# Bias rows, rotary angles and constant tables of a last block prepared in earlier stages of a three-block fp32 kernel

**Profiler page.** The page is one execution under the profiler, slowest core; times in us unless marked ns, Lnnn a source line. Parts: engine busy times, 40 slices in busy tenths (PEclk is TensorE's granted clock), DMA queues, the critical chain, the costliest instruction groups (busy, mean ns, idle before and its releaser), DMA issues.

```text
span 1708.9 us, 40074 instructions
## 1 busy us (share of the span) xinstructions
PE 1584.6 (93%) x15940; PEld 1502.1 (88%) x15940; DVE 706.3 (41%) x1545; ACT 756.7 (44%) x1268; POOL 1078.1 (63%) x548
## 2 busy tenths in 40 slices
PE   6999968889989999999999988999988999879998
PEld 6999968679868999999999875699978987669998
DVE  4332079483546333223331387543341436443300
ACT  5444436832323444454444433554434535445532
POOL 5777846472404677777778752168867863248896
PEclk9999989897997999999999998899989999889999
DMA  6454523200012444454435631045446632215452
GB/s 238 172 174 150 197 87 128 93 26 3 3 52 99 158 178 157 161 198 173 177 138 180 207 125 50 1 163 192 165 121 198 231 130 99 75 58 189 178 211 79
DMA packets 38777, 231.27 MB, mean 135 GB/s; under 512 B 4511, under 2 KB 7680, under 8 KB 17552
## 3 DMA queue, kind: packets, MB, share of 16 engines
q1 hardware_dynamic: 34560, 225.49, 37.6%
q10 hardware_dynamic: 4112, 4.31, 1.3%
HBM read 227.09 MB, written 2.62 MB: 134 GB/s over the span
## 4 chain that ended last, share of the span: by engine, by line
PE 81%; DVE 10%; issue 5%; POOL 2%; ACT 2%; DMA 0%; DVEq 0%; SPq 0%; POOLq 0%; ACTq 0%
PE PS L748 65%; DVE PS L1856 2%; POOL wlo L702 2%; PE PS L747 2%; DVE xl L1663 1%; PE PS L958 1%; PE PS L965 1%; PE PS L973 1%; PE PS L1332 1%; ACT whi L2425 1%; DVE score L2069 1%; DVE prnb L2347 1%; PE PS L997 0%; PE PS L1308 0%; PE PS L1003 0%
## 5 line engine op out<-in xcount | busy, mean ns | idle before, releaser
L702 POOL TENSOR_TENSOR wlo<-raw,whi 128x1024 fp32r<-128x1024 f32 x472 | 1026.6, 2197 | 565.4 <-ACT whi L2425 511.1
L748 PE MATMUL PS<-xh,whi 128*128 128x272 f32 (+1 forms) x2336 | 684.2, 293 | 55.0 <-POOL wlo L702 24.3
L748 PE MATMUL PS<-xl,whi 128*128 128x272 f32 (+1 forms) x2336 | 676.2, 289 | 0.0
L748 PE MATMUL PS<-xh,wlo 128*128 128x272 f32 (+1 forms) x2336 | 675.4, 289 | 0.0
L2425 ACT ACTIVATE whi<-raw 128x1024 fp32r<-128x1024 f32 x472 | 448.6, 982 | 276.4 <-PE PS L748 238.3
L748 PEld LDWEIGHTS PS<-xh,whi 128*128 128x128 f32 x2336 | 448.9, 192 | 65.7 <-issue 32.6
L748 PEld LDWEIGHTS PS<-xl,whi 128*128 128x128 f32 x2336 | 450.1, 193 | 0.3
L748 PEld LDWEIGHTS PS<-xh,wlo 128*128 128x128 f32 x2336 | 450.2, 193 | 0.0
L748 PE MATMUL PS<-hid_h,whi 128*128 128x272 f32 (+1 forms) x960 | 276.8, 288 | 16.2 <-POOL wlo L702 16.2
L748 PE MATMUL PS<-hid_h,wlo 128*128 128x272 f32 (+1 forms) x960 | 275.9, 287 | 0.0
L748 PE MATMUL PS<-hid_l,whi 128*128 128x272 f32 (+1 forms) x960 | 275.1, 287 | 0.0
(11 more groups left out here) (373 smaller groups left out, 1587.6 us busy)
## 6 DMA issues: line engine op xcount, KB each, us to landing
raw<-w_f_in_in SPq DMA_DIRECT2D x88, 1024.0 KB, 4.8
raw<-w_f_dn_in SPq DMA_DIRECT2D x64, 704.0 KB, 4.1
raw<-w_b_ff_in SPq DMA_DIRECT2D x32, 1024.0 KB, 4.8
raw<-w_rk_k_in SPq DMA_DIRECT2D x4, 1024.0 KB, 4.9
raw<-w_rk_r_in SPq DMA_DIRECT2D x4, 1024.0 KB, 4.9
raw<-w_rk_v_in SPq DMA_DIRECT2D x4, 1024.0 KB, 4.8
raw<-w_rk_o_in SPq DMA_DIRECT2D x4, 1024.0 KB, 4.9
raw<-w_at_q_in SPq DMA_DIRECT2D x4, 1024.0 KB, 4.9
```

The costliest lines, as they stand in the source:

```text
L702: nc.gpsimd.tensor_tensor(wlo[U % SPL][:, part], raw[U % RAW][:, part], whi[U % SPL][:, part].bitcast(F32), ALU.subtract).then_inc(s_lo, 1)
L748: mm(out, a, b, start=start and n == 0, stop=stop and n == 2, **kw)
```

**Starting point.**

- time, median of 3: 1705.34 us (1704.73 to 1706.39)
- the profiled execution's own time: 1710.72 us
- its span: 1708.9 us
- granted TensorE clock, mean: 0.945
- TensorE busy: 1584.6 us (93%)
- GpSimd busy: 1078.1 us (63%)
- ScalarE busy: 756.7 us (44%)
- VectorE busy: 706.3 us (41%)
- HBM traffic: 229.71 MB, 134 GB/s

**Task.**

```
def swiglu(h, w_in, w_out):
    gate, up = jnp.split(h @ w_in, 2, axis=-1)
    return (jax.nn.silu(gate) * up) @ w_out
...
    for i in range(DEPTH):
        g = norm_g[i]
        h = h + 0.5 * swiglu(rms_norm(h, g[0]), ffn_w_in[i, 0], ffn_w_out[i, 0])
        hn = rms_norm(h, g[1])
        ...                       # i = 0: rwkv7_time_mix, i = 1: dsa_attention
        h = h + 0.5 * swiglu(rms_norm(h, g[2]), ffn_w_in[i, 1], ffn_w_out[i, 1])
...
def apply_rope(x, positions):     # third block, positions is an input
    ang = positions.astype(jnp.float32)[..., None] * inv_freq
    cos = jnp.cos(ang)[:, :, None, :]
    sin = jnp.sin(ang)[:, :, None, :]
...
        bias = rel_bias[jnp.asarray(t5_causal_bucket(offs_np))].T.astype(jnp.float32)
        ...
            logits = logits + bias[None, :, None, :]
```

**Change tried.** The seven table loads (`causal` to `posi`) move from the start of f3 to the start of f2, in front of f2's weight conversions. The matmul that makes the bias rows moves from f3 to the norm of the sparse attention, and its copy out of PSUM to VectorE's work on the index keys. The store of the rows is issued ahead of the head loop of the sparse attention, and the eight loads back in turns 8 to 15 of that loop, the first behind a wait for the store. The angles are made in three pieces, in units 2, 3 and 4 of f3's input projection; the two sines stay where they were.

```diff
--- before.py
+++ after.py
@@ -828,11 +828,6 @@
 
             def swiglu(f):
                 project(f + "_in", tok[f], 0, f, norm=f)
-                if f == "f3":
-                    G = G0["f3_dn"]
-                    pe.wait_ge(s_free, G - 1)
-                    pe.wait_ge(s_bc, 112)
-                    mm(PS[0:8, bank(G) + 1, 0:384], relb[:, :], distt[:, :], start=True, stop=True).then_inc(s_bwm, 1)
                 project_down(f + "_dn", tok[f], hid_h, hid_l, T, FC,
                              lambda kk: pe.wait_ge(s_hlo, HB[f] + kk + 1))
 
@@ -1170,6 +1165,8 @@
                                 (xh[0][:, k, 0:T], xl[0][:, k, 0:T]), k == 0, k == KC - 1)
             last.then_inc(s_unit, 2)
             norm_sum("at", T)
+            pe.wait_ge(s_bc, 112)
+            mm(PS[0:8, 4, 0:384], relb[:, :], distt[:, :], start=True, stop=True).then_inc(s_bwm, 1)
 
             def at_half(name, u, mi, t0):
                 U, G = U0[name] + u, G0[name] + u
@@ -1186,6 +1183,8 @@
                 pe.wait_ge(s_free, G0["at_qi"] + u + 1)
                 if u:
                     pe.wait_ge(s_iout, 1)
+                else:
+                    pe.wait_ge(s_bw, 1)
                 pe.wait_ge(s_wt, 1)
                 for q in range(2):
                     last = mm(PS[:, 4 + 2 * u + q, 0:SEQ], rot_a[:, :], qiT[:, 2 * u + q, :], start=True, stop=True)
@@ -1677,6 +1676,23 @@
                 v.tensor_tensor(ss[:, 0:n], ss[:, 0:n], src, ALU.add).then_inc(s_ssa, 1)
                 dve.wait_ge(s_ssa, val(8 * N0[name] + tile + 1, i, per))
 
+            def angle_start():
+                dve.wait_ge(s_bc, 112)
+                dve.wait_ge(s_bst, 16)
+                step(v.tensor_copy(posf[:, :], posi[:, :]))
+                step(v.tensor_scalar(ang[:, :], posf[:, :], freq[:, 0:1], None, ALU.mult))
+
+            def angle(n):
+                turn, shift = ((0.25, math.pi / 2), (0.0, 0.0))[n]
+                step(v.tensor_scalar(posf[:, :], ang[:, :], 1 / (2 * math.pi), turn, ALU.mult, ALU.add))
+                step(v.tensor_scalar(posf[:, :], posf[:, :], MAGIC, None, ALU.add))
+                step(v.tensor_scalar(posf[:, :], posf[:, :], MAGIC, None, ALU.subtract))
+                step(v.scalar_tensor_tensor(red[:, :], posf[:, :], -C1, ang[:, :], ALU.mult, ALU.add))
+                for part in (C2, C3):
+                    step(v.scalar_tensor_tensor(red[:, :], posf[:, :], -part, red[:, :], ALU.mult, ALU.add))
+                step(v.tensor_scalar(red[:, :], red[:, :], shift, PI, ALU.add, ALU.min))
+                v.tensor_scalar(cs_b[:, n, :], red[:, :], -PI, None, ALU.max).then_inc(s_ang, 1)
+
             def swiglu(f):
                 n, name, hb = tok[f], f + "_in", HB[f]
 
@@ -1714,6 +1730,8 @@
                             second(u - 1, i)
                         if u >= 2:
                             third(u - 2, i)
+                        if f == "f3" and u in (2, 3, 4):
+                            (angle_start, lambda: angle(0), lambda: angle(1))[u - 2]()
                 turns(step, FC, 4, 4, body, 6)
                 second(FC - 1, None)
                 third(FC - 2, None)
@@ -2078,6 +2096,8 @@
             step(v.tensor_tensor(rta[0:64, 0, :], PS[0:64, 7, 0:T], cs_a[0:64, 1, :], ALU.mult))
             step(v.tensor_tensor(kiT[0:64, :], tailr[0:64, :], cs_a[0:64, 0, :], ALU.mult))
             v.tensor_tensor(kiT[0:64, :], kiT[0:64, :], rta[0:64, 0, :], ALU.add).then_inc(s_iout, 1)
+            dve.wait_ge(s_bwm, 1)
+            v.tensor_copy(biasw[:, :], PS[0:8, 4, 0:384]).then_inc(s_bw, 1)
             dve.wait_ge(s_rcm, 1)
             step.do(v.tensor_copy(rcol_a[:, 0:2, :], PS[:, 5, 0:8].rearrange("p (j c) -> p j c", c=4)))
             step.do(v.tensor_copy(rcol_a[0:META, 2, :], PS[0:META, 5, 8:12]))
@@ -2191,20 +2211,6 @@
             residual("at_o", SEQ, 2, 1, 1.0, "f3", gain["f3"], "f3")
             swiglu("f3")
 
-            dve.wait_ge(s_bc, 112)
-            step(v.tensor_copy(posf[:, :], posi[:, :]))
-            step(v.tensor_scalar(ang[:, :], posf[:, :], freq[:, 0:1], None, ALU.mult))
-            for n, (turn, shift) in enumerate(((0.25, math.pi / 2), (0.0, 0.0))):
-                step(v.tensor_scalar(posf[:, :], ang[:, :], 1 / (2 * math.pi), turn, ALU.mult, ALU.add))
-                step(v.tensor_scalar(posf[:, :], posf[:, :], MAGIC, None, ALU.add))
-                step(v.tensor_scalar(posf[:, :], posf[:, :], MAGIC, None, ALU.subtract))
-                step(v.scalar_tensor_tensor(red[:, :], posf[:, :], -C1, ang[:, :], ALU.mult, ALU.add))
-                for part in (C2, C3):
-                    step(v.scalar_tensor_tensor(red[:, :], posf[:, :], -part, red[:, :], ALU.mult, ALU.add))
-                step(v.tensor_scalar(red[:, :], red[:, :], shift, PI, ALU.add, ALU.min))
-                v.tensor_scalar(cs_b[:, n, :], red[:, :], -PI, None, ALU.max).then_inc(s_ang, 1)
-            dve.wait_ge(s_bwm, 1)
-            v.tensor_copy(biasw[:, :], PS[0:8, bank(G0["f3_dn"]) + 1, 0:384]).then_inc(s_bw, 1)
             residual("f3_dn", SEQ, 1, 2, 0.5, "b", VEC["norm_mix"], "b")
             rms("b", SEQ)
             dve.wait_ge(s_sin, 2)
@@ -2678,6 +2684,9 @@
 
 
             residual("f1_dn", T, 1, 2, "f2", "f2")
+            for dst, name in ((causal, "causal"), (rot_b, "rot_b"), (freq, "freq"), (distt, "dist"), (relb, "relb"), (spread, "spread")):
+                act.dma_start(dst[:, :], t[name]).then_inc(s_bc, 16)
+            act.dma_start(posi[:, :], t["pos"].broadcast_to([128, SEQ])).then_inc(s_bc, 16)
             swiglu_in("f2")
             residual("f2_dn", T, 1, 2, "at", "at")
             for dst, name in ((rot_a[:, :], "rot_a"), (cs_a[:, :, :], "cs_a"), (cap[:, :, :], "cap")):
@@ -2721,8 +2730,17 @@
             act.wait_ge(s_hvar, 2)
             f(hinvq[:, :], hinvq[:, :], ACT.Sqrt).then_inc(s_hroot, 1)
             hi(U0["at_o"] + 1)
+            act.wait_ge(s_bw, 1)
+            act.dma_start(t["rows"].rearrange("(p h x) -> h p x", p=128, h=8),
+                          biasw[:, :].unsqueeze(1).broadcast_to([8, 128, 384])).then_inc(s_bst, 16)
             values = bank(G0["at_o"] + 1)
+            pitch = 8 * 384 - 1
+            skewed = t["rows"][127:127 + 128 * pitch].rearrange("(p w) -> p w", w=pitch)
             for j in range(19):
+                if 8 <= j < 16:
+                    if j == 8:
+                        act.wait_ge(s_bst, 16)
+                    act.dma_start(bias[:, j - 8, :], skewed[:, (j - 8) * 384:(j - 8) * 384 + 256]).then_inc(s_bld, 16)
                 if 0 <= j - 2 < 16:
                     c = j - 2
                     w = 128 * (c % 2 + 2)
@@ -2745,19 +2763,12 @@
                         f(pra[:, j % 2, e, 0:nk], lga[:, j % 2, e, 0:nk], ACT.Exp, bias=amin[:, c:c + 1], scale=-1.0,
                           accum_out=asuma[:, c:c + 1]).then_inc(a_ex, 1)
             residual("at_o", SEQ, 2, 1, "f3", "f3", done=1)
-            act.wait_ge(a_ol, 16)
-            for dst, name in ((causal, "causal"), (rot_b, "rot_b"), (freq, "freq"), (distt, "dist"), (relb, "relb"), (spread, "spread")):
-                act.dma_start(dst[:, :], t[name]).then_inc(s_bc, 16)
-            act.dma_start(posi[:, :], t["pos"].broadcast_to([128, SEQ])).then_inc(s_bc, 16)
             swiglu_in("f3")
 
 
             for n in range(2):
                 act.wait_ge(s_ang, n + 1)
                 f(cs_b[:, n, :], cs_b[:, n, :], ACT.Sin).then_inc(s_sin, 1)
-            act.wait_ge(s_bw, 1)
-            act.dma_start(t["rows"].rearrange("(p h x) -> h p x", p=128, h=8),
-                          biasw[:, :].unsqueeze(1).broadcast_to([8, 128, 384])).then_inc(s_bst, 16)
             residual("f3_dn", SEQ, 1, 2, "b", "b")
 
             def latent(g):
@@ -2774,11 +2785,6 @@
 
             hi(U0["b_cq"] + 1)
             root("b", SEQ)
-            act.wait_ge(s_bst, 16)
-            pitch = 8 * 384 - 1
-            skewed = t["rows"][127:127 + 128 * pitch].rearrange("(p w) -> p w", w=pitch)
-            for hd in range(8):
-                act.dma_start(bias[:, hd, :], skewed[:, hd * 384:hd * 384 + 256]).then_inc(s_bld, 16)
             hi(U0["b_cq"] + 2)
             latent(0)
             hi(U0["b_ckv"])
```

**Estimate beforehand.** Where the change acts, the tensor engine was taken as the limit as long as split weights reach it. The terms -14.8 - 2.1 + 2.0 + 2.0 + 0.5 - 0.8 gave -13.2, so 1692.1 us; expected range 1687 to 1699 us.

**Outcome.** The kernel needs nearly the same time, 0.29% less.

| | before | changed |
|---|---|---|
| time, median of 20 | 1703.99 us | 1698.15 us |
| ratio, 95% interval | | 0.9971 (0.996 to 0.9981) |
| profiled execution's own time | 1710.72 us | 1698.05 us |
| its span | 1708.9 us | 1695.9 us |
| granted TensorE clock, mean | 0.945 | 0.953 |

Two of the 20 executions of the changed kernel were slow, 2068.73 and 2998.34 us; the median includes them, the ratio and its interval leave them out. The change makes the kernel 0.29% faster, 4.9 us by the ratio. The forecast was 13.2 us, so the direction was right, the time lies inside the range (near its upper end), and the size was 2.7 times the measured one.

The account below looks back on a forecast made before the run.

Parts of the forecast that it names:

- The down projection freed of angles and store: f3's down projection: without angles, copy and store its stretch falls from 84.0 to 68.7 us; -14.8 after at most 0.5 back.
- Angles in the third input projection fall into idle vector time: f3's input projection: the angles made there use time in which VectorE is idle, so they cost 0.
- The eight issues in the head loop: Sparse attention: ScalarE gets eight more issues of about 0.45 us each, 3.6 us, of which 2.0 us are charged.
- the strongest way to a slower kernel: Store not landed at the eighth head pair stops the attention over 10 us, weights stay late: about 1710 us; slower 0.03.
- Tables moved, not removed: Table loads: the stall before f3's input projection goes, -2.1 us, and one as late comes before f2, +2.0 us.
- The copy: Copy of the bias rows, moved onto the busy vector engine: costs 0.5 us.
- the small matmul: Matmul that makes the bias rows, moved from f3 into idle time: saves 0.8 us.

**Why the forecast had the direction and missed the size.**

**What was measured, and its main cause.** The change saves 4.9 us of 1704 (ratio 0.9971, 0.996 to 0.9981). Its gain lies in one stage, the third SwiGLU layer, f3: 212.3 us before from its norm to the norm of the next stage, 197.6 us after, 14.7 us less. Its down projection no longer has the stall of 7.39 us behind the angle chain, nor the one of 4.64 us that came while the store of the bias rows was on its way, nor the stretches at a granted clock of 0.50 (the 1.2 GHz level) behind them. The larger part came with the bias rows and tables: with the angles alone put back into the changed kernel f3 took 200.0 us, so 12.3 us of the 14.7 stay. Two steps of the forecast failed, and they are the main reason why the gain was 4.9 us and not 13.2. The angles in their new place were priced at nothing and cost 4.6 us in f3. The reading back of the rows in the attention's head loop was priced at 2.0 us, for the issues, which held up next to nothing, while a wait that had no term in the sum cost 5.0 us. Both costs can be taken out again, and with both out the kernel took 1683.21 us, ratio 0.9898 (0.987 to 0.9926), a gain of 17.4 us and so more than the forecast.

**The down projection freed of angles and store, -14.8 us: the right mechanism, sized a little low.** The stretch of 84.0 us had been priced by the pace of f2's down projection, 70.0 us for 545 matmuls. Scaled by count (551) and by width (256 of 272 tokens) that makes 66.6 us and not the 68.7 of the forecast. The changed kernel runs at 121 ns for a matmul, 66.8 us for 551 of them. With the two costs just named taken out, f3 took 191.2 us, 21.1 us under the kernel before, where the forecast's terms for this stage (14.8, the stall at its start of 2.1, the matmul of 0.8) make 17.7. That error runs the other way and hid a part of the two misses, so that the time still fell inside the range is in part luck. The two causes in this stretch do not add either, which the forecast did not need to know. With the angles alone moved, the kernel gained nothing (ratio 1.0001, 0.9978 to 1.0025): the store, issued 3.7 us instead of 12.2 us behind the first matmul of the down projection, kept ScalarE waiting 11.15 us for weights and TensorE 7.53 us, more than the 4.64 us before.

**"Angles in the third input projection fall into idle vector time: 0": wrong, 4.6 us.** VectorE is indeed idle most of that stage. What was not seen is that the operations would meet GpSimd's. Two multiply-adds with both inputs in SBUF, 0.89 us together between the projections, where GpSimd stood idle, took 5.04 us beside GpSimd's subtractions, each about as long as one of these (2.50 us). VectorE's next step of the layer's gate then came late, ScalarE's weight conversions are queued behind it, and TensorE stalled 2.96 and 1.58 us, with a granted clock of 0.78 in the 6 us around the first. With one of the two inputs in PSUM instead, the pair took 0.89 us while GpSimd ran, f3 fell from 197.6 to 193.0 us, and the kernel took 1694.43 us (ratio 0.9943, 0.9923 to 0.9963). An operation that kept both inputs in SBUF there took 2.69 us beside GpSimd. The Trainium skill's page "SBUF — State Buffer", section "SBUF: two separate sides", says that VectorE and GpSimd take a shared pair of SBUF ports as an exclusive lock for a whole instruction, and that a VectorE operation with two SBUF inputs is one that needs it. The trace agrees: 2.50 us with two SBUF inputs and 0.43 us with one, beside the same kind of GpSimd operation.

**The eight issues in the head loop, 2.0 us: the wrong thing was priced.** The charge was for the time in which ScalarE issues the loads that read the rows back. The cost is the wait in front of the first one: the store had been under way for 34.3 us when it landed, and ScalarE, which feeds the attention's chain, stood for 3.88 us; then the granted clock fell to 0.50 for some 8 us. The first issue took 0.35 us of these 3.88, and the seven behind it ran beside ScalarE's activations without holding them up. With the wait and the loads behind the third block's norm, the sparse attention took 160.5 us instead of 165.6, and the kernel 1693.05 us (ratio 0.9932, 0.9906 to 0.9958). Against the kernel before, with 163.6 and 161.2 us in two profiles of the same code for this stage, the loss is 2.0 to 4.4 us. The forecast had named just this wait as the strongest way to a slower kernel and set it at over 10 us; it was real and smaller, and should have stood in the sum with a part of its price. That the store is slow could be read beforehand: in the kernel before, the DMA engines moved 129 GB/s at a share of 0.71 with it, where most slices of the profile's page show 150 to 200 GB/s at a share of 0.4 to 0.5. The Trainium skill's page "DMA: Bandwidth & Descriptors", section "Rules for kernel authors", says that an outermost dimension of fewer than 16 confines a DMA to at most that many of the 16 engines. This store has the 8 heads outermost. The trace agrees with it, 0.45 of the engines' time and 49 GB/s while it ran alone; that another order of its dimensions would be faster was not tried.

**Tables moved, not removed, +2.0 and -2.1 us: right.** The conversion before f2 was held for 2.90 us, and f2 took 203.6 to 203.7 us in the five profiles that have the tables there, against 200.8 in the two that don't: +2.8 us, 0.8 more than forecast. The stall of 2.08 us at f3's start went.

**The copy +0.5, the small matmul -0.8 us.** Both are too small to be told apart here.

**The sum.** By the stages the change is worth -14.7 (f3), +2.8 (f2) and +2.0 to +4.4 (sparse attention), so -7.5 to -9.9 us; the ratio of the times says -3.2 to -6.8. The rest may lie in the third block, which lost the eight loads and was longer after (189.0 us against 186.2). With the loads in it this block took 183.4 to 187.4 us in four profiles, without them 187.1 to 189.4 us in three. Why it should be longer without them no run shows; that stays open.

**What to carry to other kernels.**

Work moved into VectorE's idle time is free only where GpSimd, which shares SBUF ports with it, does not hold them: look at what runs beside the new place, not only at the engine's busy share, and keep one of two inputs in PSUM where the work must run beside GpSimd (worth 4.6 us here). A transfer moved ahead has to be priced by its own time to landing before a wait on it is put into a busy loop; issue it early, but wait late. Where two delays stand in one stage, taking one away may give nothing until the other goes as well.

**What the runs showed of the hardware.**

A float32 multiply-add of VectorE over 128x256 with two SBUF inputs took 2.50 us when it began within a GpSimd subtraction of about 2.5 us, 0.42 us while GpSimd was idle, and 0.43 us when it began 0.11 us ahead of GpSimd's operation or together with it. With one input in PSUM it took 0.43 us beside GpSimd. A store of 1536 KB, read from 8 partitions and repeated 128 times, took 34.3 us; while nothing else was loaded the DMA engines moved 49 GB/s at 0.45 of their time. A weight load of 704 KB issued 2 us behind such a store took 18.5 us to land, against a median of 4.1 us, and one of 1024 KB in the attention's head loop 18.8 us against 4.8 us.
